# Gate product of the time mix with its weights as the moving operand, and attention's own keys computed once

**Profile.** The page is one execution under the profiler, slowest core; times in us unless marked ns, Lnnn a source line. Parts: engine busy times, 40 slices in busy tenths (PEclk is TensorE's granted clock), DMA queues, the critical chain, the costliest instruction groups (busy, mean ns, idle before and its releaser), DMA issues.

```text
span 455.6 us, 9569 instructions; the slowest of 8 cores (439.2 to 455.6 us)
## 1 busy us (share of the span) xinstructions
PE 389.1 (85%) x4126; PEld 245.0 (54%) x4126; DVE 240.5 (53%) x415; ACT 168.2 (37%) x332; POOL 48.7 (11%) x93
## 2 busy tenths in 40 slices
PE   0289899979999997997888979898878894999994
PEld 0067677657767584353556746586756352333331
DVE  2695777854787489998862662135642216010003
ACT  3645444482345123015554453147770011011101
POOL 8210011110011002024000000002120000000000
PEclk9999999997999999899969897659995697899998
DMA  7854718313200704888535333499971898799900
GB/s 191 208 94 91 188 47 282 87 46 94 75 17 2 234 2 128 263 254 290 142 97 170 125 101 129 141 331 341 327 282 23 245 386 292 229 322 339 388 17 23
DMA packets 53051, 80.19 MB, mean 176 GB/s; under 512 B 7632, under 2 KB 29552, under 8 KB 53008
## 3 DMA queue, kind: packets, MB, share of 16 engines
q1 hardware_dynamic: 50080, 77.31, 53.9%
q10 hardware_dynamic: 2928, 2.26, 2.7%
HBM read 78.22 MB, written 1.05 MB: 174 GB/s over the span
## 4 chain that ended last, share of the span: by engine, by line
PE 64%; DVE 20%; ACT 7%; issue 6%; DMA 2%; SPq 0%; DVEq 0%; ACTq 0%
PE PS L506 18%; PE PS L542 12%; PE PS L553 10%; PE PS L719 4%; DVE Tt L1353 3%; ACT UV L1181 2%; PE PS L809 2%; DMA xs<-xT 2%; ACT SV L1170 2%; DVE PS L1381 2%; DVE stmp L1378 2%; DVE XX L1471 1%; PE PS L844 1%; PE PS L682 1%; PE PS L574 1%
## 5 line engine op out<-in xcount | busy, mean ns | idle before, releaser
L506 PE MATMUL PS<-r1h,whi 128*128 128x512 f32 x136 | 57.1, 420 | 10.0 <-DVE r1l L1248 5.5
L506 PE MATMUL PS<-r1l,whi 128*128 128x512 f32 x136 | 55.5, 408 | 0.0
L506 PE MATMUL PS<-r1h,wlo 128*128 128x512 f32 x136 | 55.4, 408 | 0.0
L939 ACT ACTIVATE ytmp<-PS 128x512 f32<-128x512 f32 (+2 forms) x17 | 9.8, 579 | 92.4 <-PE PS L553 62.1
L506 PEld LDWEIGHTS PS<-r1h,whi 128*128 128x128 f32 x136 | 27.1, 199 | 24.7 <-issue 18.3
L542 PE MATMUL PS<-panel,hf 128*64 128x512 f32 x128 | 31.3, 646 | 1.7 <-issue 1.7
L506 PEld LDWEIGHTS PS<-r1h,wlo 128*128 128x128 f32 x136 | 27.1, 199 | 6.1
L542 PE MATMUL PS<-ring,hown 128*64 128x256 f32 (+1 forms) x128 | 28.5, 552 | 2.1 <-DMA ring<-w_in 2.0
L506 PEld LDWEIGHTS PS<-r1l,whi 128*128 128x128 f32 x136 | 27.3, 200 | 5.4
L553 PE MATMUL PS<-panel,f 128*64 128x512 f32 x128 | 28.1, 594 | 0.0
L1587 DVE TENSOR_TENSOR f<-rl 128x512 f32<-128x512 f32 x4 | 2.8, 693 | 35.2 <-ACT rl L1215 35.2
(11 more groups left out here) (240 smaller groups left out, 723.0 us busy)
## 6 DMA issues: line engine op xcount, KB each, us to landing
ring<-w_in SPq DMA_DIRECT2D x32, 512.0 KB, 5.0
panel<-w_up SPq DMA_DIRECT2D x16, 1024.0 KB, 8.6
panel<-w_down SPq DMA_DIRECT2D x16, 1024.0 KB, 13.1
raw<-w_in SPq DMA_DIRECT2D x17, 512.0 KB, 4.2
ring<-w_br SPq DMA_DIRECT2D x8, 512.0 KB, 3.9
panel<-w_br SPq DMA_DIRECT2D x4, 1024.0 KB, 8.4
panel<-w_out SPq DMA_DIRECT2D x4, 1024.0 KB, 15.8
xs<-xT SPq DMA_DIRECT2D x4, 512.0 KB, 8.2
```

Source lines behind the costliest of these rows:

```text
L506: r = mm(bank(bank_), w[:, n % 2, kc, :], x[:, kc, :], start=(kc == 0 and k == 0), stop=(kc == KC - 1 and k == 2))
L939: A(ytmp[j % 2][0:k, 0:ncol], bank(6 + j % 2)[0:k, 0:ncol], ACT.Copy).then_inc(S("job_ev"), 1)
```

**Starting point.**

| | us |
|---|---|
| median of 3 runs | 456.81 |
| lowest, highest | 449.84, 460.25 |
| profiled execution, device time | 457.31 |
| profiled execution, span of the slowest core (core 0) | 455.6 |
| spans of the 8 cores | 439.2 to 455.6 |
| TensorE busy, slowest core | 389.1 (85%) |
| VectorE, ScalarE, GpSimd busy | 240.5, 168.2, 48.7 |

**Computes.**

```python
# time mixing: its output gate (gd: 160 columns, w_gate_up: 160 x 1024)
g = jax.nn.sigmoid(gd) @ w_gate_up
...
return (y + bonus.reshape(B, T, RWKV_WIDTH)) * g

# attention: 2 heads of keys and values, each of 64 columns, for 16 query heads
q, k, v = jnp.split(proj[..., :attn_cols], [ATTN_WIDTH, ATTN_WIDTH + KV_WIDTH], axis=-1)
kb = band_keys(k.reshape(B, nc, CHUNK, N_KV_HEADS, HEAD_DIM), nc)
logits = jnp.einsum('bcqhgd,bcshd->bchgqs', qc, kb) * (HEAD_DIM ** -0.5)
```

**Patch.** The gate's product takes `wg` as the moving operand (512 columns at a time, in two halves of the partitions) and `sg` as the weights, so that its result stands by frames. ScalarE copies it from bank 7 to `ytmp[1]`, and TensorE transposes it back in four pieces, between the token transposes of chunk 0 and of chunk 1. The copy to `gS` stands after the first chunk's copies. Attention's keys are computed once, and ScalarE copies each head to both halves; their weights arrive in one transfer.

```diff
-    kvw = at_kib("kvw", [KC, 3 * P], 176)
+    kvw = at_kib("kvw", [KC, 2 * P], 176)
...
-                for g in range(2):
-                    for p in range(2):
-                        sp.dma_start(kvw[:, :, P * g + 64 * p:P * g + 64 * p + 64],
-                                     win_s[:, :, K0 + 64 * g:K0 + 64 * g + 64]).then_inc(S("kvw_in"), 16)
-                sp.dma_start(kvw[:, :, 2 * P:], win_s[:, :, V0:V0 + P]).then_inc(S("kvw_in"), 16)
+                sp.dma_start(kvw[:], win_s[:, :, K0:K0 + 2 * P]).then_inc(S("kvw_in"), 16)
...
-        pe.wait_ge(S("kvw_in"), 16 * 5)
+        pe.wait_ge(S("kvw_in"), 16)
         pe.wait_ge(S("hown"), 1)
         pe.wait_ge(S("k_sh"), KC)
-        for g in range(2):
-            for kc in range(KC):
-                r = mm(bank(0)[:, P * g:P * g + P], kvw[:, kc, P * g:P * g + P], hown[:, kc, :], start=(kc == 0),
-                       stop=(kc == KC - 1))
         for kc in range(KC):
-            r = mm(bank(0)[:, 2 * P:3 * P], hown[:, kc, :], kvw[:, kc, 2 * P:], start=(kc == 0), stop=(kc == KC - 1))
+            mm(bank(0)[:, 0:P], kvw[:, kc, 0:P], hown[:, kc, :], start=(kc == 0), stop=(kc == KC - 1))
+        for kc in range(KC):
+            r = mm(bank(0)[:, P:2 * P], hown[:, kc, :], kvw[:, kc, P:], start=(kc == 0), stop=(kc == KC - 1))
         r.then_inc(S("kv_mm"), 1)
...
-                pe.wait_ge(S("kv_ev"), 2)
+                pe.wait_ge(S("kv_ev"), 1)
...
-        for m in range(KC):
-            ms_ = slice(P * m, P * m + P)
-            mm(bank(7)[:, CH * m:CH * m + CH], wg[:, 0, ms_], sg[:, 0, :], start=True, stop=False)
-            r = mm(bank(7)[:, CH * m:CH * m + CH], wg[0:GDN - P, 1, ms_], sg[0:GDN - P, 1, :], start=False, stop=True)
+        for k, rows in ((0, P), (1, GDN - P)):
+            for half in range(2):
+                r = mm(bank(7)[64 * half:64 * half + 64, :], sg[0:rows, k, :], wg[0:rows, k, T * half:T * half + T],
+                       start=(k == 0), stop=(k == 1))
         r.then_inc(S("g_mm"), 1)
         combine(BA_J)
...
         to_tokens(0)
+        pe.wait_ge(S("g_ev"), 1)
+        for i in range(4):
+            r = tr(bank(7).rearrange("p (two i t) -> p two i t", two=2, i=4)[:, :, i, :], ytmp[1][:, P * i:P * i + P], ident[:])
+        r.then_inc(S("g_mm"), 1)
         to_tokens(1)
...
-        A(flat(kd), bank(0)[:, 0:2 * P], ACT.Copy).then_inc(S("kv_ev"), 1)
-        A(vtok[:], bank(0)[:, 2 * P:3 * P], ACT.Copy).then_inc(S("kv_ev"), 1)
+        for g in range(2):
+            for e in range(2):
+                A(kd[64 * e:64 * e + 64, g, :], bank(0)[64 * g:64 * g + 64, 0:P], ACT.Copy)
+        A(vtok[:], bank(0)[:, P:2 * P], ACT.Copy).then_inc(S("kv_ev"), 1)
...
         act.wait_ge(S("g_mm"), 1)
-        act.wait_ge(S("bonus_p"), 1)
-        A(gS[:], v8(bank(7)), ACT.Copy).then_inc(S("g_ev"), 1)
+        A(ytmp[1][:], bank(7), ACT.Copy).then_inc(S("g_ev"), 1)
...
         tokens_out(0)
+        act.wait_ge(S("g_mm"), 2)
+        act.wait_ge(S("bonus_p"), 1)
+        A(gS[:], v8(bank(7)), ACT.Copy).then_inc(S("g_ev"), 1)
         tokens_out(1)
...
-        dve.wait_ge(S("g_ev"), 1)
+        dve.wait_ge(S("g_ev"), 2)
```

**Forecast.** TensorE's own work was taken to set the time where the change acts. 5.5 us from the gate and 1.9 us from the keys make 7.4 us: 456.8 becomes 449.4, predicted as 449.5 us, between 443.5 and 455.0.

**Outcome.** The edit saved 1.3% of the run time.

| | before | after |
|---|---|---|
| median, us | 455.07 (4 runs) | 446.25 (4 runs) |
| lowest to highest, us | 449.84 to 460.25 | 445.31 to 448.43 |
| profiled execution: device time, us | 457.31 | 445.31 |
| its spans by core, us | 439.2 to 455.6 | 433.8 to 443.6 |

The ratio is 0.9873 (95% interval 0.9825 to 0.992): 5.8 us of 455. It compares undisturbed executions only, which is why it lies nearer to 1 than the ratio of the two medians. Measured once more, beside its parts, the same kernel had 0.9824 (0.9794 to 0.9855).

The account below looks back on a forecast made before the run.

Parts of the forecast that it names:

- 5.5 us from the gate: Gate product up to the state loop: net gain counted for the slowest core, with 6.5 to 7 us on core 0.
- 1.9 us from the keys: Attention's key product: half goes, 3.77 us become 1.9; panel products and norms follow on the chain, so 1.9 us are gained.
- The gate product stands alone on the chain, and what follows moves up: Gate product, 289.90 to 299.77 us: 9.87 us on the chain without a gap; transposes, token copies and state loop follow.
- Four matmuls of 512 columns cost 0.9 us at full clock: New gate product: sixteen such matmuls took 3.58 us, 0.224 us each, so four take 0.9 us at full clock.
- The new product and the transposes behind it run at half clock: Gate stretch on core 0: half clock throughout, so the new product takes 1.8 us; four added transposes take 1.04 us.
- The weights' prefetch keeps up: Feed-forward network: the prefetch of its weights should still keep up with the earlier start; no size given.
- The way to the other side: Feed-forward products: some 17 us more at half clock cost 8.5 us, state loop's start 2 us slower; 460 us, no separate chance.

**Why the time was forecast within its range, and where the reasoning failed.**

The kernel became 1.3% faster by the first measurement and 1.8% by the second, 446.25 and 447.27 us; 449.5 was forecast, between 443.5 and 455.0. The main cause is TensorE's work on the chain of waits: the gate product in its new form took 4.2 us off with the keys left as they were (ratio 0.9909), and the halved key product took 3.9 us off with the gate left as it was (ratio 0.9915). Measured together they gave 8.0 us. With the key product issued twice, and the rest of the keys' part left in, no gain over the kernel before can be told (0.9973, interval 0.9933 to 1.0012). The forecast was 5.5 us from the gate and 1.9 us from the keys; that their sum, 7.4 us, lies between the two measurements, 5.8 and 8.0 us, is in part luck, as the first was too high by 1.3 us and the second too low by 2.0 us or more.

- **The gate product stands alone on the chain, and what follows moves up: right.** From its start to the first product of the state loop the mean over the cores went from 13.4 to 7.4 us. With the new product's matmuls issued three times over, this stretch was 3.9 us longer in the mean.
- **Four matmuls of 512 columns cost 0.9 us at full clock: half of what they took.** The step took 16 rows of the trace for 16 matmuls, in the panel products (the products of 64 frames). A float32 matmul leaves two rows here: the four show as eight and took 1.89 us at full clock, 0.236 us a row, near the 0.224 us a row of the panel products.
- **The new product and the transposes behind it run at half clock: wrong, and this is the step that matters.** It took the slow stretch as something that comes at this place whatever TensorE does. The runs show that the old product brought it on, in nearly all cores. In 30 of 32 core records (eight cores in each of four executions) with the old form, 64 moving columns behind each load of 128 weight columns, the granted clock fell to 0.50 between 1.3 and 5.5 us into the product, TensorE being busy throughout it; in none of 32 with 512 moving columns did it fall before the state loop, not even when the product was made as long as the old one had been at full clock (5.7 us). Which trait of the old form does it, no run separates. The step leaned on core 0 of one execution, where the clock fell 1.4 us ahead of the product, one of the two exceptions. And it had core 5 the wrong way round: not the second half of the old product ran at full clock there but the first, in pairs of 0.36 us up to 293.7 us, and then in pairs of 0.62 us.
- So the gate's gain has two parts: of the old product at full clock, 16 pairs of 0.36 us or 5.8 us, 1.9 us are left; and the half clock, which cost the second part of the old product and the transposes behind it, is gone. With the new product three times over, the stretch took 11.4 us in the mean, against 13.4 with the old product and 7.4 with the new one: by this some 3.9 us come from the shorter product and 2.0 us from the clock, net of the added transposes and copy.
- The Trainium skill, page "TensorE: Matmul & The Clock Gate", Part 1, says that the slow clock is the default and that activity releases it, and it names idle gaps as what brings the slow clock back. The first fits the trace: on core 5 of the kernel before the clock came back at 300.6 us, while TensorE worked through the token transposes. On the second the measurement decides otherwise for this case: on that core it fell in a stretch of 10.00 us of which the profile shows 10.00 us busy.
- The errors in the price and in the clock had opposite signs: 0.9 us doubled for the clock is 1.8 us, and 1.89 us was measured. So the sum for the product itself came out, by luck: neither reason held.
- **5.5 us from the gate in the slowest core: too high by 1.3 us, and with another make-up.** 4.2 us were measured (interval 2.9 to 5.4 us). The mean stretch to the state loop became 5.9 us shorter, but some of it was lost behind: from the loop's first product to the transposes at its end it takes 51.2 us in place of 49.4. 0.7 us of that lie between the loop's first product and its first update of the state (3.6 us in place of 2.9), where ScalarE now still has the copy to `gS` and the second chunk's copies to do; that copy of 0.6 us was counted. Over the rest of the loop the traces show more time at half clock, 14.4 us of the loop in the mean in place of 11.6 us; whether the change brings this on was not tried. Not counted was that ScalarE issues four transfers ahead of its first token copies: of these, 2.3 us now stand on the chain (0.83, 0.82 and 0.66 us on core 1), while the first token transposes are done. Before, they were issued while TensorE worked through its slow transposes (299.8 to 302.3 us on core 0). Moving that issue was not tried.
- **1.9 us from the keys: right in the stretch, short in the time.** The key product fell from 3.77 to 1.98 us, and the solve's transposes start 1.8 us sooner after its start. The time fell by 3.9 and 5.1 us in two measurements whose intervals end at 2.0 and 2.4 us. The mean over the eight cores of the span fell by 2.6 and 2.1 us (standard errors 0.8 and 0.5), which 1.8 us fits; the slowest core, which sets the time, gained more than the mean, and why stays open. The traces do not settle it, as from the key product to the gate product they give 1.1 us with a standard error of 0.8.
- **The weights' prefetch keeps up: right.** From the loop's end to the last addition it takes 96.4 to 96.9 us with the whole change and 96.5 to 98.7 us without the new gate.
- **The way to the other side, a further slow stretch in the feed-forward products for 460 us in all, did not come**: from the loop's end to the last addition the kernel became no longer.

**What to carry to other kernels.**

With few output rows to a product, try the long operand as the moving one and the short one as the weights, even if transposes and a copy are the price: here 32 rows of 64 columns became 8 of 512, for 4.2 us of 456. Look at the granted clock inside a stretch, on every core and not only at its busy share: here a product without a gap was itself what dropped the clock, and its price included the slow work behind it. And count what a row of the trace is (here half a float32 matmul) before a price is taken from it.

**What was unexpected in the hardware.**

A fall of the granted clock with TensorE 100% busy, told above. And in the profiled execution before, a third level in the stages behind the state loop; two stretches of the same length, on core 6 and on core 1:

```profile
388.00:408.00 20.00, 20.00 (x86) 6.72 (x84) 1.39 (x2) 2.92 (x5) 0.00 (x0) 0.88 0.98 325
```

```profile
388.00:408.00 20.00, 20.00 (x98) 6.99 (x96) 2.08 (x3) 2.99 (x5) 0.00 (x0) 1.00 1.02 358
```

In 20 us core 6 did 86 instructions and core 1 did 98; in slices of 2 us core 6 reads 0.81 over and over, as do cores 2, 3, 4, 5 and 7, while cores 0 and 1 never do. The third level is not the change's doing: from the loop's end to the last addition it took 98.7 us in the mean there, and 96.5 to 96.7 us in the three other executions with the old gate product.
